# Order of VectorE's second convolution among the gate splits in a two-layer decoder step

### What is the reference?

```python
z = x @ w_in + b_in
z_a, z_b, z_g, q, z_m = jnp.split(z, SPLITS, axis=-1)
u = z_a[..., :D_A] * jax.nn.sigmoid(z_a[..., D_A:])
c_a = causal_depthwise_conv(concat([buf_a, u]), w_conv_a, b_conv_a)       # 31 taps, 512 channels
y_a = jax.nn.silu(layer_norm(c_a, ln_a_g, ln_a_b)) @ w_a_out
c_b = causal_depthwise_conv(concat([buf_b, z_b]), w_conv_b, b_conv_b)     # 4 taps, 1024 channels
h_seq, h_last = rg_lru(c_b, h0, w_rg_a, b_rg_a, w_rg_x, b_rg_x, lru_lambda)
y_b = (h_seq * jax.nn.gelu(z_g)) @ w_b_out
y_c = attention(q, mem_k, mem_v) @ w_c_out                                # 4 heads, 256 memory tokens
g = jax.nn.sigmoid(z_m).reshape(bsz, t, 3, D_MODEL)
merged = g[:, :, 0] * y_a + g[:, :, 1] * y_b + g[:, :, 2] * y_c
x = layer_norm(ALPHA * x + merged @ w_mix_out, ...)
x = layer_norm(ALPHA * x + ffn(x), ...)
```

### What does the change do?

VectorE's order in both layers is changed; the arithmetic on the data is the same. Four of the first convolution's 30 taps no longer stand behind `zb 4`, `zb 5`, `zg 0` and `zg 5`; one is run after the loop over the units passed (`TAPS_FIRST`), and five go among the first three gate splits. `conv_b` takes one block at a time, with one block behind each of the gate splits 2 to 7 and the last two in the `yc` stage, so that four blocks instead of two come after the mean is taken off. The first four samples' low parts (`samples_lo(0)`) stand behind gate split 1 instead of 3. `near` lets a split be placed for a unit up to six units ahead instead of four. TensorE waits for eight counts of `conv_b_done` instead of four. In the dense part VectorE's program has 21 more increments of a semaphore that nothing waits for.

```diff
--- before.py
+++ after.py
@@ -75,6 +75,7 @@
 MEAN_AFTER = 4
 TAIL, HEAD = T, T + NSAMP
 LAST = 3
+TAPS_FIRST = 1
 SCORES = [0, 1, 2, 3, 8, 4, 5, 6, 7, 9]
 BRANCHES = [(2, "yc"), (0, "ya"), (1, "yb")]
 SEG_A = K_A - 1 + DSEQ
@@ -596,7 +597,7 @@
         def near(u, step):
 
             return (plan.split[u] < sum(done <= step for done in split_steps) + AHEAD and
-                    u < sum(done <= step for done in plan.unit_done) + 2 * AHEAD)
+                    u < sum(done <= step for done in plan.unit_done) + SLOTS)
 
         def four_samples(v, q):
 
@@ -1326,19 +1327,17 @@
                .then_inc(spl_ready, 1)
 
             for l in range(DEPTH):
-                def conv_b(j0):
-
-                    for j in (j0, j0 + 1):
-                        emptied(dve, l, "zb", j)
+                def conv_b(j):
+
+                    emptied(dve, l, "zb", j)
                     for k in range(K_B):
-                        for j in (j0, j0 + 1):
-                            w = col(l, "w_conv_b", K_B * j + k)
-                            for out, in_ in ((cb[:, j, 0:SEQ], zb[:, j, k:k + SEQ]),
-                                             (samp(cb[:, j, SEQ:T]), seg_b(j, k, DSEQ))):
-                                if k == 0:
-                                    ins = dve.tensor_scalar(out, in_, w, col(l, "b_conv_b", j), ALU.mult, ALU.add)
-                                else:
-                                    ins = mac(out, in_, w, out)
+                        w = col(l, "w_conv_b", K_B * j + k)
+                        for out, in_ in ((cb[:, j, 0:SEQ], zb[:, j, k:k + SEQ]),
+                                         (samp(cb[:, j, SEQ:T]), seg_b(j, k, DSEQ))):
+                            if k == 0:
+                                ins = dve.tensor_scalar(out, in_, w, col(l, "b_conv_b", j), ALU.mult, ALU.add)
+                            else:
+                                ins = mac(out, in_, w, out)
                         if k < K_B - 1:
                             link(ins)
                         else:
@@ -1409,21 +1408,27 @@
                         largest(n)
                     if key == (l, "zg", 5):
                         probabilities()
+                    if key not in ((l, "zb", 4), (l, "zb", 5), (l, "zg", 0), (l, "zg", 5)):
+                        tap(taps.pop(0))
+                for _ in range(TAPS_FIRST):
                     tap(taps.pop(0))
-                for k in taps:
-                    tap(k)
                 def samples_lo(q):
 
                     dve.wait_ge(oh_ready, (H_C + 2) * l + H_C + q + 1)
                     frees(dve.tensor_tensor(four_samples(oTl, q), diagonal(bank(l, "ot", q)),
                                             four_samples(oTh, q).bitcast(F32), ALU.subtract), l, "ot", q)
 
+                blocks_b = list(range(JB))
                 for n in range(KT):
                     split_at(l, "g", 2, n)
-                    if n == 3:
+                    if n == 1:
+                        tap(taps.pop(0))
                         samples_lo(0)
-                    if n in (0, 1, 2, 6):
-                        conv_b({0: 0, 1: 2, 2: 4, 6: 6}[n])
+                    for _ in range((2, 1, 1)[n] if n < 3 else 0):
+                        if taps:
+                            tap(taps.pop(0))
+                    if 2 <= n < KT:
+                        conv_b(blocks_b.pop(0))
                     if n == MEAN_AFTER + 1:
                         filled(dve, l, "mean", 0)
                         dve.wait_ge(conv_a_tap, K_A * (l + 1))
@@ -1452,6 +1458,8 @@
                     dve.wait_ge(lna_sig, JA * l + j + 1)
                     dve.tensor_tensor(sa[:, j], sa[:, j], sg[:, j], ALU.mult).then_inc(lna_done, 1)
                 split_at(l, "yc", 5)
+                conv_b(blocks_b.pop(0))
+                assert not blocks_b and not taps
                 for n in range(KT):
                     split_at(l, "yc", n)
                     filled(dve, l, "yc", n)
@@ -1567,6 +1575,7 @@
                         emptied(dve, l, "u", f)
                         if f:
                             hidden_lo(f - 1)
+                            dve.sem_inc(dve_placed, 1)
                     hidden_lo(FT - 1)
                     split_for(last_rows(l, "down", FT))
                     residual(2 * l + 1, l, "down")
@@ -1966,7 +1975,7 @@
                         blocks((l, yk, n), hi, lo, T, kt=4, unit=(h[:, half], low[:, half]))
                     if br == 2:
 
-                        pe.wait_ge(conv_b_done, 4 * (l + 1))
+                        pe.wait_ge(conv_b_done, JB * (l + 1))
                         for n in range(2 * JB):
                             if n % JB == 0:
                                 w = weights(pe, l, "rg", n // JB)
```

### Where does the old version spend its time?

The page is one execution under the profiler, slowest core; times in us unless marked ns, Lnnn a source line. Parts: engine busy times, 40 slices in busy tenths (PEclk is TensorE's granted clock), DMA queues, the critical chain, the costliest instruction groups (busy, mean ns, idle before and its releaser), DMA issues.

```text
span 1918.6 us, 30252 instructions
## 1 busy us (share of the span) xinstructions
PE 1806.6 (94%) x11495; PEld 1564.9 (82%) x11496; DVE 1454.7 (76%) x2067; ACT 1050.2 (55%) x1191; POOL 132.1 (7%) x159
## 2 busy tenths in 40 slices
PE   7998999899999999899979999999999999999993
PEld 7887899799987989789957777878787888888782
DVE  6998686665535899868576667888888888886766
ACT  4453654534334535374354566677777676765553
POOL 1110000000000111000012001020202020100000
PEclk9999999999999999999989999999999999999997
DMA  7564344344443554534336669999999999996763
GB/s 265 201 227 180 110 143 145 111 175 154 144 143 114 192 202 167 188 134 142 132 137 254 270 250 390 360 354 357 348 355 351 362 347 376 331 384 218 277 241 90
DMA packets 119393, 447.10 MB, mean 233 GB/s; under 512 B 11056, under 2 KB 11184, under 8 KB 118784
## 3 DMA queue, kind: packets, MB, share of 16 engines
q1 hardware_dynamic: 112288, 424.45, 59.9%
q0 software_dynamic: 7008, 21.34, 3.5%
HBM read 435.68 MB, written 12.67 MB: 234 GB/s over the span
## 4 chain that ended last, share of the span: by engine, by line
PE 39%; issue 4%; DVE 3%; ACT 2%; DMA 2%; SPq 0%; POOLq 0%; DVEq 0%; ACTq 0%; POOL 0%
PE psum L2053 11%; PE psum L2054 11%; PE psum L2055 11%; PE psum L2077 2%; ACT wph L639 2%; DMA e_ring<-experts 1%; DVE wpl L645 1%; PE psum L1767 1%; PE psum L2109 1%; PE psum L2118 1%; DVE hT L1711 0%; DMA out_acc<-arena,rows_out 0%; DVE stats L1201 0%; DVE arena L1704 0%; DMA x<-out_acc 0%
## 5 line engine op out<-in xcount | busy, mean ns | idle before, releaser
L645 DVE TENSOR_TENSOR wpl<-e_ring,wph 128x2048 fp32r<-128x2048 f32 x269 | 607.3, 2291 | 95.0 <-ACT wph L639 93.8
L639 ACT CAST wph<-e_ring 128x2048 fp32r<-128x2048 f32 x269 | 502.3, 1904 | 136.9 <-DMA e_ring<-experts 68.9
L589 DVE TENSOR_TENSOR wl<-ring,wh 128x1024 fp32r<-128x1024 f32 x234 | 285.3, 1224 | 202.6 <-ACT wh L583 201.8
L1781 PE MATMUL psum<-xTh,wh 128*128 128x320 f32 x1184 | 377.4, 319 | 38.7 <-DVE wl L589 22.8
L1782 PE MATMUL psum<-xTl,wh 128*128 128x320 f32 x1184 | 371.8, 314 | 0.0
L1783 PE MATMUL psum<-xTh,wl 128*128 128x320 f32 x1184 | 371.6, 314 | 0.0
L583 ACT CAST wh<-ring 128x1024 fp32r<-128x1024 f32 x234 | 243.5, 1046 | 156.6 <-PE psum L1802 71.2
L2053 PE MATMUL psum<-wph,xe 128*128 128x512 f32 (+1 forms) x768 | 296.3, 386 | 9.2 <-issue 5.3
L2054 PE MATMUL psum<-wph,xe 128*128 128x512 f32 (+1 forms) x768 | 291.0, 379 | 0.0
L2055 PE MATMUL psum<-wpl,xe 128*128 128x512 f32 (+1 forms) x768 | 289.6, 377 | 0.0
L1781 PEld LDWEIGHTS psum<-xTh,wh 128*128 128x128 f32 x1184 | 227.8, 192 | 51.5 <-DVE wl L589 32.1
(11 more groups left out here) (323 smaller groups left out, 2260.9 us busy)
## 6 DMA issues: line engine op xcount, KB each, us to landing
e_ring<-experts SPq DMA_DIRECT2D x264, 1024.0 KB, 6.0
ring<-stream SPq DMA_DIRECT2D x274, 512.0 KB, 3.2
lnp<-rows POOLq DMA_DIRECT2D x4, 1024.0 KB, 6.0
x<-x POOLq DMA_DIRECT2D x3, 512.0 KB, 5.6
arena<-x0T SPq DMA_DIRECT2D x2, 640.0 KB, 5.9
o_a<-arena POOLq DMA_DIRECT2D x2, 540.0 KB, 8.1
o_k<-arena POOLq DMA_DIRECT2D x2, 512.0 KB, 6.4
o_v<-arena POOLq DMA_DIRECT2D x2, 512.0 KB, 8.4
```

The lines of the kernel that those rows point to most:

```text
L589: dve.tensor_tensor(wl[:, q % SPLITS, :], ring[:, u % SLOTS, :], wh[:, q % SPLITS, :].bitcast(F32), ALU.subtract).then_inc(lo_done, 1)
L639: act.copy(wph[:, SLOT_OF[m % NPOS], :], ring_place(m).rearrange("p u c -> p (u c)")).then_inc(hi_e, 1)
L645: dve.tensor_tensor(wpl[:, s, :], ring_place(m).rearrange("p u c -> p (u c)"), wph[:, s, :].bitcast(F32), ALU.subtract).then_inc(lo_e, 1)
L1781: pe.matmul(out, h[:, k], hi[:, k], start=(k == 0), stop=False)
```

### What were the times without the change?

| | |
|---|---|
| time, median of 3 (lowest, highest) | 1917.92 us (1915.24, 1921.36) |
| the profiled execution: time, span | 1920.39 us, 1918.6 us |
| TensorE matmul busy | 1806.6 us, 94% |
| TensorE weight load busy (overlaps) | 1564.9 us, 82% |
| VectorE busy | 1454.7 us, 76% |
| ScalarE busy | 1050.2 us, 55% |
| GpSimd busy | 132.1 us, 7% |
| granted TensorE clock, mean | 0.978 |

### Faster or slower?

Slower: a run takes 0.79% more time than it did.

The changed kernel took 1932.84 us (median of 4, 1932.02 to 1935.03) against 1918.57 us before (median of 4, 1915.24 to 1921.36): ratio 1.0079, 95% interval 1.0062 to 1.0096, so 14.3 us slower where 11 us faster were forecast.

The account below looks back on a forecast made before the run. TensorE was taken to set the pace where the change acts. Gains of 12.3 us of waits and 1.7 us of clock, less 3.0 us for moved blocks, gave 11.0 us, so 1906.9 us; predicted 1907 us, range 1900 to 1916.

Parts of the forecast that it names:

- VectorE was not short of time there but late: Gate stage: TensorE's waits for VectorE's low parts (6.9 us layer 0, 3.5 + 1.9 us layer 1) come from VectorE's order.
- 5 us or more come off the delay ahead of the first gate split.: Three of five taps stay ahead of the first gate's split, removing 5 us or more, over TensorE's 3.0 to 3.5 us wait.
- All of the 12.3 us of waits are gone.: Gate stage, both layers: every TensorE wait for VectorE's low parts was counted as removed, a gain of 12.3 us.
- 1.5 us per layer of the moved blocks reach TensorE.: yc stage: of 5 us convolution per layer moved behind the mean, 1.5 us delay TensorE, a cost of 3.0 us in all.
- A quarter of the clock's loss comes back, 1.7 us.: Granted clock loses 3.4 us in each layer; fewer gaps win back a quarter, a gain of 1.7 us.
- The opposite outcome that I had named: Strongest way to end slower: late yc products and gate banks, ScalarE held up, expert loop shifted; about 1925 us, slower 0.09.
- The late products with yc: Part of the slower case (0.09): moved blocks delay products with yc and gate banks by their full 5 us in both layers.
- A ScalarE held up by the wider look-ahead: Part of the slower case (0.09): splits asked for earlier make ScalarE stand at units not yet loaded; no separate size.
- The experts: Part of the slower case (0.09): the expert loop shifts in VectorE's code; no separate size.

### Why was the prediction wrong?

**Main cause.** The change takes five taps (12.4 us of VectorE per layer) out of the stretch ahead of the gate splits, where VectorE then only waits for ScalarE's high parts, and puts them among the gate splits, where it has no time to spare. With all taps in their old places and all else as changed the kernel took 1921.9 us instead of 1932.8; moving the taps alone, in the kernel before, made it 1941.8 instead of 1918.3. VectorE's idle time ahead of the splits from 100 to 165 us rose from 4.2 to 16.2 us. From the split of gate unit 2 (164.43) to `oTl` (206.4) it then works 42.0 us without a break, and TensorE needs `oTl` for yc: TensorE goes from gate block 0 to yc in 47.1 us, of which 9.1 are waits for VectorE. The second part is the pair of convolution blocks moved into the yc stage: taking them back ahead of the mean as well brought 8.6 us more, to 1913.3. With both taken back the rest of the change (single blocks, wider look-ahead, the samples' low parts placed earlier) is 5 us faster than the kernel before. The three are differences between successive runs, so 11.0 + 8.6 - 5 must come near the 14.3 us measured; they hold for this one order of taking things back, as in the kernel before the same move of the taps cost 23.5 us.

**The step that failed first: "VectorE was not short of time there but late".** It was in part late: with taps and blocks taken back, so with no work moved but single blocks and splits in other places, the kernel was 5 us faster than before. But it had no room for what the change moves in, and the sum of the prediction has no term for 12.4 us of taps per layer in that stretch; this is the term put at nothing, and it measured 11.0 us. The step rested on the places of two waits and left the sum out. The gate stretch of layer 0 in the kernel before, 149 to 206 us, shows VectorE busy for 47.92 us of 57:

```profile
149.00:206.00 57.00, 47.43 (x295) 41.71 (x294) 47.92 (x121) 23.85 (x37) 0.00 (x0) 0.94 0.45 166
```

TensorE spent 57 us there, of which 9.6 us were waits (6.9 for low parts, 1.4 for `oTl`, 1.3 for ScalarE) and 3.4 us lost clock (57 x 0.06): by estimate 44 us of its own pace. VectorE's work in the window was 4 us more than that already. Not all of it is tied to the window (11.5 us are taps ahead of the first gate split), so the sum warns and does not price. In the changed kernel VectorE is busy 40.3 of the 41 us from 165 to 206.

The Trainium skill, "Perfetto Trace Analysis", section "Optimizing Scalar/DVE Operations", says that breaking up instructions may let work be done sooner where VectorE is not saturated yet causes bubbles. Here the instructions kept their 128x256 elements and only the pairs of blocks were broken up, and VectorE was at 84% in the stretch, so no run here tests that advice. The waits for low parts did fall, from 22.8 to 12.6 us over the span, but with the look-ahead of four units put back they were 28.7 us: it is not the single blocks alone. The same page, section "Optimization Strategy", has the most contended engine change between regimes; in the trace of the changed kernel it does, as TensorE has 94% of the whole span and VectorE 98% of the 41 us behind the move.

**"5 us or more come off the delay ahead of the first gate split."** TensorE's 3.0 us of waiting there did go, but not by this. From the transposes of the probabilities to gate block 0 it took 12.2 us before, 9.1 us in the changed kernel, and 9.3 us with all taps in their old places: splits that stand between the taps bring the 3 us, and two taps fewer bring nothing. I counted the two taps that leave the stretch of five and overlooked the places behind `zb 4`, `zb 5` and `zg 0`, which became empty too. What came off was filled with 6.8 us of waiting for the load of gate unit 2, whose ring slot comes free only after the first product with the cached values. The cast of that unit had waited for its load in the kernel before as well (7.8 us, start at 162.42; now 9.6 us, at 163.35), so its split could not come earlier. An engine in program order that comes early to a wait for a load gained nothing by it here. Work that stands behind that wait is not done in it.

**"All of the 12.3 us of waits are gone."** Nearly right for the waits named: for low parts 1.5 us of 6.9 are left in layer 0, 1.6 of 5.4 in layer 1, and TensorE reached the mean 8.0 and 6.8 us faster. But the lack of time came out one step later: 4.1 us for the mean's bank and 3.5 to 3.7 us for `oTl` in each layer. With one block placed behind the removal of the mean the first fell to 1.4 us, the second grew to 7.7 us, and the time was the same 1932.8 us.

**"1.5 us per layer of the moved blocks reach TensorE."** The mechanism was right, the size was not: taking the two blocks out of yc brought 8.6 us in all where 3.0 were counted. In the traces of these two kernels 4.3 us of it lie between the start of yc and the end of the `rg` products in layer 0 and 3.0 us in layer 1; the rest is not located. The two blocks take 5.4 us; the idle time counted against them, some 3 us of waiting for splits in yc, stayed idle, since the blocks stand at other places of VectorE's order.

**"A quarter of the clock's loss comes back, 1.7 us."** It did in the two gate stretches (0.94 before and 0.97 after over the 57 us of each) and was lost again behind them: the mean granted clock went from 0.978 to 0.977. The old gap at 176 to 190 us now has 1.00, but the new gaps bring the low clock at other places. In the changed kernel (5 us windows of layer 0, then layer 1's yc):

```profile
195.00:200.00 5.00, 4.16 (x18) 4.20 (x19) 4.89 (x8) 0.00 (x0) 0.00 (x0) 0.67 0.14 32
205.00:210.00 5.00, 3.23 (x13) 3.27 (x14) 4.89 (x14) 1.07 (x1) 0.00 (x0) 0.70 0.26 90
818.00:860.00 42.00, 35.28 (x180) 30.99 (x178) 26.64 (x57) 25.59 (x42) 0.00 (x0) 0.88 0.25 88
```

In the kernel before (layer 1's yc):

```profile
818.00:860.00 42.00, 41.12 (x250) 37.69 (x249) 26.67 (x39) 33.07 (x56) 0.00 (x0) 1.00 0.36 126
```

Behind the wait of 4.1 us the clock granted is 0.67, behind the one of 3.5 us 0.70, both a mix of 1.2 and 2.4 GHz; in layer 1 42 us at 0.88 cost 5.0 us where before it was 1.00. The Trainium skill, "TensorE: Matmul & The Clock Gate", section "What's actually happening", has the clock fall to 1.2 GHz behind idling and return with work. This trace agrees: a clock below 1.00 stands behind the waits of 4.1 and 3.5 us.

**The rivals.** The opposite outcome that I had named mixed three causes. The late products with yc were one of them and real, at 8.6 us. A ScalarE held up by the wider look-ahead was not: with the look-ahead of four units put back the changed kernel was 4 us slower (1936.8 us). The experts were not either: from the first to the last expert matmul the changed kernel is 2.6 us shorter. No run takes the additional semaphore increments out alone, but the kernel of 1913.3 us has them too, and through the dense part the offset against before does not grow (+6.3 us ahead of it, +4.8 at the transposes of layer 1). The strongest cause, the moved taps, I had not priced at all: I had it on the side of the gain.

### What carries over to other kernels?

Before work of an in-order engine is moved, take the stretch that receives it from the last wait which that engine can't shorten (here for the load of a unit) to the next result that the leading engine needs. Add up two sums for it: the engine's busy time with what moves in, and the leading engine's time without its waits and at full clock. If the first is the larger, what moves in comes out as waiting; look instead for stretches in which the engine waits for something that can't come sooner, and keep the work in those. Idle time ahead of such a wait can't be spent behind it: with the five taps left out VectorE idled 13 us at the splits of gate units 2 to 4, and TensorE still waited 5.0 us for `oTl` behind the chain that followed. Nor does a full engine mean that no order helps: in the fastest of these kernels (1913.3 us) VectorE is busy 53.8 of the 57 us from 149 to 206, more than before. Idle time in a mean over a stretch that contains the very waits one wants to remove is not spare time.

### What did the runs show of the hardware beyond that?

With the five taps gone from the stretch ahead and a look-ahead of six units, TensorE lost time in layer 0 before the gate stretch even began. From the first products with the cached keys (97.6 us before) to the transposes of the probabilities (149.6) the offset against before grows by 1.6 us in the changed kernel, by 1.6 with one convolution block placed behind the removal of the mean and by 1.8 with the five taps left out. It grows by 0.1 with all taps back, and with the taps moved but the look-ahead at four units it does not either (-0.2 in the changed kernel with four units, +0.3 with the taps alone moved). So it takes both, and layer 1 has nothing of it. In the changed kernel the granted clock is 0.97 there over 50 us, 1.5 us, behind a wait of 2.1 us for a low part; with all taps back the wait is 1.8 us and the clock 1.00. ScalarE's cast for that low part starts at 128.96 us, as before (129.04), though TensorE was 1.8 us ahead of before at the second products with cached keys (114.83 and 116.60). Why the clock falls behind the one wait and not behind the other is left open.
